# Six weight tiles between the latent heads: one full-precision matmul against three rounded ones, with the rounding on GpSimd

**Profiler page.** How to read it: one execution, slowest core, us unless ns; L and a number is a source line. 1 busy time by engine, 2 the same in 40 slices (tenths; PEclk the granted TensorE clock), 3 DMA queues, 4 the chain that set the end, 5 groups by cost and what they waited for, 6 DMA issues and landing times.

```text
span 943.0 us, 16802 instructions
## 1 busy us (share of the span) xinstructions
PE 927.1 (98%) x7091; PEld 822.4 (87%) x7091; DVE 598.0 (63%) x941; ACT 471.0 (50%) x705; POOL 62.3 (7%) x79
## 2 busy tenths in 40 slices
PE   9999999999999999999999999999999999999998
PEld 8999987787778789999988789888888799998886
DVE  6785445557678766666653769578767565565434
ACT  5654335546774454444444674646436445554331
POOL 1000000021002300000000000003350000000000
PEclk9999999999999999999999999999999999999999
DMA  9996552243446535555553442221001344555521
GB/s 324 289 286 226 188 195 91 90 154 136 154 187 249 188 137 190 191 194 193 192 199 120 179 159 90 90 100 82 3 3 54 138 179 179 191 194 201 207 91 46
DMA packets 16875, 149.87 MB, mean 159 GB/s; under 512 B 1744, under 2 KB 6224, under 8 KB 8352
## 3 DMA queue, kind: packets, MB, share of 16 engines
q1 hardware_dynamic: 14688, 140.24, 40.1%
q0 software_dynamic: 1296, 5.24, 3.0%
q10 hardware_dynamic: 816, 3.31, 0.9%
HBM read 144.59 MB, written 4.19 MB: 158 GB/s over the span
## 4 chain that ended last, share of the span: by engine, by line
PE 85%; DVE 5%; ACT 4%; issue 2%; DMA 2%; POOL 1%; SPq 1%; DVEq 0%; ACTq 0%; POOLq 0%
PE bank L696 65%; PE bank L653 4%; PE bank L1487 3%; DMA weights<-weights_dram 2%; DVE W_LOW L2293 2%; PE bank L889 1%; ACT W_HIGH L1718 1%; POOL HN L3193 1%; PE bank L930 1%; PE bank L967 1%; DVE ARENA L2340 1%; PE bank L1354 1%; PE bank L1248 0%; DMA X<-x_dram 0%; PE bank L896 0%
## 5 line engine op out<-in xcount | busy, mean ns | idle before, releaser
L2293 DVE TENSOR_TENSOR W_LOW<-weights,W_HIGH 128x2048 fp32r<-128x2048 f32 (+1 forms) x98 | 224.6, 2292 | 201.0 <-ACT W_HIGH L1718 200.8
L1718 ACT ACTIVATE W_HIGH<-weights 128x2048 fp32r<-128x2048 f32 (+1 forms) x98 | 186.7, 1906 | 229.2 <-PE bank L696 226.6
L696 PE MATMUL bank<-OVER_HT,W_HIGH 128*128 128x256 f32 x608 | 171.2, 282 | 0.1
L696 PE MATMUL bank<-OVER_HN,W_HIGH 128*128 128x256 f32 x608 | 170.8, 281 | 0.0
L696 PE MATMUL bank<-OVER_HT,W_LOW 128*128 128x256 f32 x608 | 170.7, 281 | 0.0
L696 PEld LDWEIGHTS bank<-OVER_HT,W_HIGH 128*128 128x128 f32 x608 | 114.7, 189 | 0.6 <-DVE W_LOW L2293 0.3
L696 PEld LDWEIGHTS bank<-OVER_HN,W_HIGH 128*128 128x128 f32 x608 | 114.7, 189 | 0.0
L696 PEld LDWEIGHTS bank<-OVER_HT,W_LOW 128*128 128x128 f32 x608 | 114.7, 189 | 0.0
L696 PE MATMUL bank<-W_LOW,HID_HIGH 128*128 128x512 f32 x200 | 77.8, 389 | 0.0
L696 PE MATMUL bank<-W_HIGH,HID_HIGH 128*128 128x512 f32 x200 | 77.8, 389 | 0.0
L696 PE MATMUL bank<-W_HIGH,HID_LOW 128*128 128x512 f32 x200 | 77.8, 389 | 0.0
(11 more groups left out here) (533 smaller groups left out, 1867.9 us busy)
## 6 DMA issues: line engine op xcount, KB each, us to landing
weights<-weights_dram SPq DMA_DIRECT2D x62, 2048.0 KB, 7.9
weights<-weights_dram SPq DMA_DIRECT2D x3, 1024.0 KB, 8.9
bias_rows_dram<-ARENA POOLq DMA_DIRECT2D x1, 3072.0 KB, 39.5
BIAS<-params_dram ACTq DMA_DIRECT2D x1, 1997.0 KB, 13.0
weights<-weights_dram SPq DMA_DIRECT2D x1, 1664.0 KB, 6.8
weights<-weights_dram SPq DMA_DIRECT2D x1, 1584.0 KB, 6.2
weights<-weights_dram SPq DMA_DIRECT2D x3, 512.0 KB, 5.3
X<-x_dram ACTq DMA_DIRECT2D x2, 512.0 KB, 4.5
```

The costliest lines, as they stand in the source:

```text
L696: ins = pe.matmul(o, left[a][k], right[b][k], start=(first and k == 0 and a + b == 0), stop=(last and k == n - 1 and a == 1))
L1718: act.activation(like_source(piece_parts(k)[0], k), piece_source(k), ACT.Copy).then_inc(sem("pieces_high"), 1)
L2293: dve.tensor_tensor(low, piece_source(k), high.bitcast(F32), ALU.subtract)\
```

**Timings so far.**

- median of 3 runs: 944.48 us (943.75 to 945.2)
- span of the profiled execution: 943.0 us
- TensorE matmul busy: 927.1 us, 98%
- VectorE busy: 598.0 us, 63%
- ScalarE busy: 471.0 us, 50%
- GpSimd busy: 62.3 us, 7%

**Reference program.**

```python
def second_block(x, ...):
    u = _rms(h, ln_mix_g[l])
    p = u @ w_in[l]
    p_rwkv, p_mla, p_gdn = _split(p, (RWKV_IN, MLA_IN, GDN_IN))
    y_rwkv = rwkv7_time_mix(p_rwkv, ...)
    y_mla = mla_attention(p_mla, ...)        # 4 latent heads
    y_gdn = gated_deltanet(p_gdn, ...)
    ...
def gated_deltanet(p, conv_w, ...):
    q, k, v, gate, b, a = _split(p, GDN_SPLITS)
    qkv = jnp.concatenate([q, k, v], axis=-1)
    qkv = lax.conv_general_dilated(qkv, conv_w[:, None, :], window_strides=(1,), padding=[(GDN_CONV - 1, 0)], ...)
    q, k, v = jnp.split(jax.nn.silu(qkv), 3, axis=-1)
    ...
```

**Patch.** Fillers 2 to 7 run as three passes, with the parts of the activations that earlier tiles of the projection used. For each of them GpSimd copies the 128x1024 weights into one of two rounded buffers and then writes the remainder in place, over the weights in the ring. A buffer is rewritten only when TensorE has read the tile two before. The two buffers lie over the query and key areas of the latent heads, so GpSimd begins when these have been transposed. The job ("in2", 5, 1) becomes fillers 6 and 7, at the same place. The output of the thirteenth convolution lies over the rounded activations, so it gets a wait for that job.

```diff
+SPLIT_FILLERS = [2, 3, 4, 5, 6, 7]
...
+        FILLER_HIGH = [over(f"FILLER_HIGH{i}", "ARENA", 16896 + 1024 * i, [KD, P]) for i in range(2)]
...
+        def filler_place(n):
+
+            return 4 + n // 4, n // 2 % 2, n % 2
+
+        def filler_parts(n):
+
+            slot = weight_slots("in2", filler_place(n)[0])[0]
+            low, src = [t[:, :].rearrange("p (k n) -> p k n", k=KD)[:, :, n % 4 * P:(n % 4 + 1) * P] for t in (RING_LOW[slot], rings[slot])]
+            return FILLER_HIGH[n % 2][:, :, :], low, src
+
+        def wait_filler_read(eng, n):
+
+            i, j, t = filler_place(n)
+            if t:
+                eng.wait_ge(sem("jobs_written"), JOB_AT["in2", i, j] + 1)
+            else:
+                eng.wait_ge(sem("filler_halves"), sum(1 for f in SPLIT_FILLERS if f <= n and f % 2 == 0))
...
             def filler(n):
 
-                i, j, t = 4 + n // 4, n // 2 % 2, n % 2
+                i, j, t = filler_place(n)
                 w = chunk("in2", i, KD, 512)
                 o = open_job(("in2", i, j)) if t == 0 else job_bank(("in2", i, j))
-                ins = product_f(o[:, t * S:(t + 1) * S], w, (n % 4) * P)
+                if n in SPLIT_FILLERS:
+                    pe.wait_ge(sem("fillers_split"), SPLIT_FILLERS.index(n) + 1)
+                    ins = product3(o[:, t * S:(t + 1) * S], [[part[:, k, :] for k in range(KD)] for part in filler_parts(n)[0:2]],
+                                   stream2_tiles)
+                else:
+                    ins = product_f(o[:, t * S:(t + 1) * S], w, (n % 4) * P)
                 if t:
                     close_job(ins)
+                elif n in SPLIT_FILLERS:
+                    ins.then_inc(sem("filler_halves"), 1)
...
             spread_rows([("kk_r", 0), ("kk_r", 1)], KROWS)
-            f_job("in2", 5, 1)
+            filler(6)
+            filler(7)
...
                 dve.wait_ge(sem("conv_tanh"), n + 1)
+                if n == 13:
+                    job_arrived(dve, ("in2", 5, 1))
                 dve.scalar_tensor_tensor(out=conv_tile(n)[2], in0=TH[:, n % 2, :], scalar=1.0, in1=ACC[:, n % 2, :],
                                          op0=ALU.add, op1=ALU.mult).then_inc(sem("conv_done"), 1)
...
+            fill_arrived(pool, ("mla_T", 3))
+            for at, n in enumerate(SPLIT_FILLERS):
+                slot, turn = weight_slots("in2", filler_place(n)[0])
+                pool.wait_ge(sem(f"weights_in{slot}"), 16 * turn)
+                if at >= 2:
+                    wait_filler_read(pool, n - 2)
+                high, low, src = filler_parts(n)
+                pool.tensor_copy(high, src).then_inc(sem("fillers_high"), 1)
+                pool.wait_ge(sem("fillers_high"), at + 1)
+                pool.tensor_tensor(low, src, high.bitcast(F32), ALU.subtract).then_inc(sem("fillers_split"), 1)
```

**Outcome.** Change in run time: +1.0%.

The changed kernel takes 953.79 us (median of 4 runs, 953.34 to 955.02) against 944.37 us (4 runs) before: a ratio of 1.0105, with a 95% interval of 1.0093 to 1.0117. It is 9.4 us slower. The profiled execution has a span of 951.5 us.

A forecast was written before the change was run, and what follows sets the result against it. TensorE is hardly ever idle, but a ScalarE and VectorE chain also bounds the stretch, so of 3.9 us saved about 0.35 + 0.37 = 0.7 us remains, less possible tenths for contention: 943.9 us, range 942.2 to 946.0.

The forecast's parts named there:

- contention with VectorE may take back some tenths: Six changed tiles: GpSimd's new work beside VectorE was expected to cost some tenths of a us.
- 0.35 and 0.37 us: VectorE-caused ScalarE wait at 612.71 us, and VectorE's wait for the key rows at 627.48: what earlier tiles can give back.
- What bounds the stretch: Between the heads a ScalarE and VectorE chain keeps its lengths; from 627.5 to 639.9 us these two set the pace.
- The gain: Six tiles save 3.9 us on TensorE, but only about 0.7 us reaches the end; tiles 6 and 7 give nothing.
- 2.8 had been worked out: A three-pass tile: 24 matmuls of 0.117 us, about 2.8 us against 3.46, saving 0.65 us each.
- GpSimd's own pace: GpSimd has 5 us or nearly so per tile from 599.3 us, so TensorE rarely waits for it.
- the 4.7 us allowed: Upper bound for GpSimd's two 128x1024 operations per tile, from one subtraction of that size at 2.36 us.
- The case named as the strongest way to slower: GpSimd takes 7 us per tile, TensorE waits about 2 us at several; 948 us. Slower by over 0.2%: chance 0.11.

**Why the prediction was wrong.**

The prediction was 943.9 us, in a range of 942.2 to 946.0; the kernel took 953.79 us, against 944.37 before.

**The main cause.** GpSimd's whole casts and subtractions made VectorE stand still: its instructions with two inputs in SBUF, and a scaling and casts with one, went on only when the GpSimd instruction beside them had ended. VectorE was on the path. The measured sum: with the three passes alone, and no work on GpSimd, the kernel took 943.55 us; with the casts added 944.79 us; with casts and subtractions 953.79 us. With GpSimd's work alone and every tile in full precision it took 955.58 us. In the changed kernel's trace seven entries of VectorE are longer than before by 11.6 us in sum. So the work of GpSimd loses 10 to 11 us, the passes give back 0.8 us, and the sum is the 9.4 us that were measured.

**It is what GpSimd reads, and the length of each instruction, not how busy it is.** With 2.9 us of memsets for each tile in place of 3.4 us of casts and subtractions the kernel took 944.36 us, as before. Three taps of a convolution, 1.52 us, took 4.09 us beside a whole cast and a whole subtraction, 1.75 us beside pieces of them, 1.76 us where they met only a cast of 1.04 us, and 1.52 us beside a memset of 0.95 us. The page "SBUF — State Buffer" of the Trainium skill, section "Who interferes with whom", says that a VectorE instruction with two SBUF inputs contends with a GpSimd instruction that reads SBUF, not with one that only writes it. The taps agree: 4.09 us beside readers, 1.52 us beside a memset. The same section says that the engine that comes second is blocked for the whole instruction of the first; here a VectorE difference on six partitions, 0.41 us, took 2.54 us beside a subtraction of 2.36 us.

**The step that failed.** The prediction said of VectorE and GpSimd side by side that "contention with VectorE may take back some tenths". That term measured 10 to 11 us. No row stood behind it, though the trace of the kernel before has the price, in a later stage:

```profile
685.94 1.80 POOL L3248 TENSOR_TENSOR ARENA<-ARENA 64x768 f32<-64x768 f32 x1
```

```profile
686.03 1.99 DVE L2908 TENSOR_TENSOR ARENA<-ARENA 128x256 f32<-128x256 f32 x1
...
689.29 0.38 DVE L2908 TENSOR_TENSOR ARENA<-ARENA 128x256 f32<-128x256 f32 x1
```

A VectorE product with two inputs in SBUF took 1.99 us where its like took 0.38, and it ended at 688.02, behind the GpSimd instruction that ended at 687.74. A tile now brings one such instruction of 1.04 us and one of 2.36 us into a stretch in which, by the prediction's own reading, an earlier TensorE can give back only 0.35 and 0.37 us before VectorE and ScalarE set the pace. What bounds the stretch was read rightly, and what follows from it for slower VectorE instructions was not drawn.

**The gain was right in size.** The forecast was 0.7 us, with most of the saving lost to VectorE and ScalarE. The passes alone agree with it: 0.8 us less, with an interval from 2.4 us less to 0.2 us more, so the time by itself doesn't rule out that nothing was gained; in the trace the key rows' product comes 0.96 us earlier after the first scores, and TensorE waits 2.4 us for VectorE and ScalarE. A tile takes 2.96 us, where 2.8 had been worked out from a product with 38 columns of weights, so it saves 0.5 us and not 0.65; that changed little, since TensorE isn't the last there.

**GpSimd's own pace was right.** Its two operations took 3.4 us for a tile, under the 4.7 us allowed (up to 3.8 us where VectorE held the cast up), and TensorE never waited for it in this stretch, nor did VectorE at the new wait of the thirteenth convolution. The case named as the strongest way to slower, GpSimd at 7 us for a tile with TensorE waiting for it, did not occur in this change. It did occur when the operations were cut into eight pieces: 8.0 us for a tile, 9.4 us of waits of TensorE, and 957.01 us.

**How the loss reaches the end.** The taps come late, so ScalarE, whose order of work stands behind them, copies the turned probabilities late, and TensorE waits 2.99 us for them; at the transposes behind the last filler it waits 4.34 us for VectorE. That point comes 46.5 us after the first latent scores, before the change 37.3: 9.2 us later. (The profiled spans differ by only 8.5 us, mainly because this execution of the changed kernel came to its first scores 1.6 us earlier, ahead of every changed tile.) From there the path is TensorE's again, so nothing is won back. The windows of the changed kernel (us, PE, PEld, DVE, ACT and POOL busy, granted clock, DMA share, GB/s) show one more part:

```profile
617.00:621.00 4.00, 3.89 (x18) 3.51 (x19) 3.35 (x8) 2.63 (x7) 0.87 (x1) 0.57 0.94 397
647.50:651.00 3.50, 3.42 (x21) 2.83 (x24) 2.48 (x6) 2.68 (x8) 0.00 (x0) 0.50 0.00 0
641.00:655.00 14.00, 8.63 (x100) 6.61 (x100) 11.89 (x27) 9.19 (x25) 0.00 (x0) 0.76 0.19 78
```

After its two long waits TensorE is granted about half its clock, 0.57 and 0.50, near or at the 1.2 GHz level, for 3.5 to 4 us; before the change the windows 617 to 621 and 641 to 655 us are at 1.00, now at 0.57 and 0.76. Behind the second wait the path up to the last group of eight matmuls of the masks' products takes 5.57 us instead of 4.42, so the clock adds about 1.2 us, as an estimate. It comes behind the waits, and was not tried by itself. How VectorE's late instructions and this clock share the 10 us exactly is left open.

**What to carry to other kernels.**

Work for an idle GpSimd that reads SBUF is free only if VectorE has room beside it: before moving a large operation there, look at what VectorE does in that stretch, which of its inputs lie in SBUF, and how long one GpSimd instruction is. A stage of the old trace in which the two already work side by side can show the price. Cutting that instruction shortens VectorE's waits but lengthens GpSimd's work, so it helps only where nobody waits for the result. And where a stretch is bound by a chain of two engines, price what the change does to each of them, not only to the engine that it speeds up.

**What was not expected of the hardware.**

A GpSimd cast of 128x1024 takes 1.04 us and the subtraction 2.36 us; eight pieces of 128x128, with next to nothing of VectorE's beside them, take 1.97 and 3.40 us, so a cut costs 0.13 to 0.15 us each. With short pieces both engines are held for short times: VectorE's longest waits vanish, while the slowest piece of a subtraction takes 1.18 us where the median is 0.46. And a memset on GpSimd, which didn't touch the taps with two SBUF inputs, did hold a VectorE cast of 6x256 with one input: it took 1.01 us in place of 0.27.
